# Rows and gate chain inside the attention stage, and early partial sums of three output tiles, in a hybrid decoder layer on eight cores

## The chip, the cores and the metric

The kernel runs on the 8 cores of one Trainium2 chip, and its time is the device time of the slowest core in microseconds. All cores run one program, in which each branches to the code of its own share of the tokens. Cores don't wait for each other.

## The reference, cut to what matters

One step of a hybrid layer for a prompt of 2,048 tokens and 8 sample groups of 8 tokens, model width 1,024:

```python
a = rms_norm(x, g_mix_pre);  z = a @ w_in
qk_pre, v_m, o_m, gates, q_a, k_a, v_a = split(z)
qk, new_conv = causal_conv(qk_pre, conv_buf, w_conv);  qk = silu(qk)
gates = gates + b_gates                       # 5 input and 5 forget gates
h_m, C, n, m = mlstm_chunkwise(q_m, k_m, v_m, gates[..., :5], log_sigmoid(gates[..., 5:]), C0, n0, m0)
h_m = sigmoid(o_m) * rms_norm(h_m, g_mh)      # 5 heads of 128
h_a = dilated_attention(q_a, k_a, v_a)        # 6 heads of 64
mix = concatenate([h_m, h_a]) @ w_out
x = x + rms_norm(mix, g_mix_post)
hf = rms_norm(x, g_ffn_pre)
x = x + rms_norm((silu(hf @ w_gate) * (hf @ w_up)) @ w_down, g_ffn_post)   # hidden 2816
```

It returns x of both groups, the new attention rows, and the new states C, n, m and the convolution's last rows. All is in float32.

## The kernel before, in words

**Shares.** A core owns 320 (cores 0 to 2), 256 (3, 4), 224, 192 or 160 (5, 6, 7) prompt tokens and 8 sample tokens; `mine` is own + 8 (328, 264, 232, 200, 168). Tokens lie in tiles of up to 128: `NO` own tiles (3 on cores 0 to 4, 2 on cores 5 to 7) and `NP` tiles before them ("pre"), which are recomputed for keys, values and the mlstm state. A core with fewer own tokens has more tokens before them.

**Weights.** Every product of weights is done as three bf16 matmuls with high and low parts (`three()`, L250, L251, L252), 8 k-tiles of 128, so 24 matmuls for a tile. The weights come as float32 in one stream of jobs (`Weights`): V_A, K_A, Q_A, V_M, V_M+1, O_M, O_M+1, HEADS to HEADS+4, OUT to OUT+2, FFN, DOWN. A job is loaded by SP in two halves into two raw buffers (L214), its high part is copied by ACT (`split_high`, L230), its low part is subtracted by DVE or POOL (`split_low`, L238), into one of two cut buffers; `w_high` and `w_split` count halves. A half of V_M has 1,536 elements in a partition, one of O_M 1,280, one of OUT and OUT+1 1,536.

**Stages.** `stage_projections`, `stage_attention`, `stage_mlstm` and `stage_mix_and_ffn` follow each other, with a barrier of all engines between (L196). Each engine's order is written out by hand in its block.

**Attention** has U = 18 units on cores 0 to 2 (three head pairs, three query tiles, two heads) and 12 on the others. For a unit u TensorE does `scores(u)` into one of two double banks `ps_s[u % 2]` (its last matmul, L663, adds the far scores), DVE `add(u)` (L768, bias and minimum), ACT the exponential (L720), DVE `scale(u)` (L774, L776), TensorE `turn(u)` (L676, transposes), ACT `high(u)` (L727), DVE `low_part(u)` (L782), TensorE `weigh(u)`. `far_scores` of two heads are kept by ACT `keep_far` (L739). At the end of a head pair ACT and DVE write the output (`output`, L732, L786). ACT and POOL also split V_M and V_M+1 here. The order on TensorE:

```python
far_scores(0); scores(0); scores(1); far_scores(1); scores(2); turn(0)
for u in range(U):
    turn(u + 1); weigh(u); scores(u + 3)     # and far_scores every second unit
```

and DVE's is `add(0), add(1), scale(0), low_part(0)`, then for each u `scale(u + 1)`, `add(u + 2)`, `low_part(u + 1)`.

**mLSTM, first half: rows.** A row is one token tile by one job: 24 matmuls into `ps_u[r % 2]`. Their order: V_M and V_M+1 of the own tiles (`own_value`), V_M and V_M+1 of the tiles before (`value`, `value_high`, `value_low`), O_M and O_M+1 of the own tiles (`output_gate`, ACT Tanh, L1184). Between the first rows TensorE does the gate chain: `gate_sums` (L982 and on, cumulated log forget gates), `gate_rows` (L997, transposes), `gate_back` (L1007, after DVE's L1401), each when DVE and ACT have done their part (softplus with ACT, L1173 to L1177; `log_gates` and `log_weights` with DVE, L1345 to L1377). The attention of the sample group (`SA_AT`) stands between rows as well.

**mLSTM, second half: units.** G + 6 steps g; in each TensorE does `unit(g)` (24 matmuls, keys or queries of a head), `turn_keys(g-3)` (L1072), `state(g-4)`, `own_scores(g-3)`, `own_products(g-4)` (L1114 to L1123) and `own_ends(g-6)` (L1134 to L1139), where they apply. From g = G on there is no unit any more: this is the tail, in which TensorE waits for DVE's steps (L1521, L1535, L1557, L1574). POOL splits the low part of OUT+1 at g = G+1 and G+2. The heads' output goes to `k.mix`, whose 8 k-tiles are 5 mlstm heads (0 to 4) and 3 head pairs of attention (5 to 7).

**Mix and FFN.** `project(e)` takes event e = (h, m): half h of the own tokens and output tile m of 8, 24 matmuls into a ring of six banks. ACT keeps square and value of it (`keep`, L1930, L1940), POOL adds the squares up (L2091, L2095), TensorE sums over partitions (L1830, L1833), and the inverse norm goes through DVE and TensorE (`inverse_rows`, L1840). ACT's order has the splits of FFN weights between the first keeps. POOL waits for the load of x (`x_in`) before its first sum.

## Time and profile before

| | us |
|---|---|
| three runs | 752.25, 757.1, 816.9 (median 757.1) |
| the profiled execution | 747.41 |
| its span on the slowest core, 7 | 745.6 |
| shortest core, 3 | 711.8 |
| TensorE busy on core 7 | 669.2 (90%) |
| VectorE, ScalarE, GpSimd busy on core 7 | 429.0, 293.6, 149.2 |

In the rows below PE is TensorE's matmuls, DVE VectorE, ACT ScalarE, POOL GpSimd, SP the queue that issues the DMAs. "<- X L776" names what ended a wait: line 776 on engine X; "PEq L196" is the barrier. PEclk is the mean granted clock of TensorE in a stretch, as a share of 2.4 GHz. A wait's three numbers are the total, how many there were, and the longest.

### The profile page before, as it was taken

How to read it: one execution, taken by the hardware profiler on the slowest of the kernel's cores; microseconds unless marked ns; L12 is line 12 of the kernel's file. 1: busy time of each engine (PE TensorE's matmuls, PEld its weight loads, DVE VectorE, ACT ScalarE, POOL GpSimd, SP SyncE). 2: the span in 40 equal slices, each digit the busy share in tenths (PEclk: the TensorE clock that was granted, in tenths of full speed). 3: DMA queues.
4: the chain of work that ended last, by engine and by line, in shares of the span. 5: the costliest groups of instructions: out<-in, count | busy, mean ns of one | idle time of the engine just before them, and what ended most of it. 6: DMA issues, size and time to landing. Idle time of an engine off the chain costs nothing. (4 is left out here: it accounts for less than half of the span.)

```text
span 745.6 us, 13982 instructions; the slowest of 8 cores (711.8 to 745.6 us)
## 1 busy us (share of the span) xinstructions
PE 669.2 (90%) x5732; PEld 486.0 (65%) x5732; DVE 429.0 (58%) x836; ACT 293.6 (39%) x540; POOL 149.2 (20%) x211
## 2 busy tenths in 40 slices
PE   0899989996999899999999899999984979999894
PEld 0455544565877556767885656566552969988894
DVE  3578823435456433122434768777873469999762
ACT  2556523213345221011223334343434446667550
POOL 0254520000111100000001121121404343443211
PEclk9999999999567799799999999999995869999998
DMA  6899723102131602000213010111112827889931
GB/s 171 253 312 307 242 61 91 62 10 89 56 128 43 200 3 84 2 0 2 72 35 111 33 57 12 57 49 49 54 43 73 320 57 237 251 286 312 302 143 38
DMA packets 27455, 87.76 MB, mean 118 GB/s; under 512 B 5773, under 2 KB 9174, under 8 KB 27168
## 3 DMA queue, kind: packets, MB, share of 16 engines
q1 hardware_dynamic: 26054, 81.46, 34.5%
q0 software_dynamic: 1328, 5.32, 2.4%
q8 instruction: 47, 0.77, 0.5%
q14 instruction: 26, 0.21, 0.1%
HBM read 82.75 MB, written 4.01 MB: 116 GB/s over the span
## 5 line engine op out<-in xcount | busy, mean ns | idle before, releaser
L238 DVE TENSOR_TENSOR share_f_w_cut<-share_f_w_raw,share_f_w_cut 128x1024 bf16<-128x1024 f32 (+1 forms) x60 | 89.5, 1532 | 14.4 <-ACT share_f_w_cut L230 14.4
L250 PE MATMUL share_m_ps_u<-share_w_cut,share_x_hi 128*128 128x384 bf16 (+7 forms) x304 | 92.8, 305 | 2.8 <-PEq L196 2.6
L251 PE MATMUL share_m_ps_u<-share_w_cut,share_x_hi 128*128 128x384 bf16 (+7 forms) x304 | 92.6, 305 | 0.0
L252 PE MATMUL share_m_ps_u<-share_w_cut,share_x_lo 128*128 128x384 bf16 (+7 forms) x304 | 92.5, 304 | 0.0
L250 PE MATMUL share_f_ps<-share_f_h_in,share_f_w_cut 128*128 128x168 bf16 x352 | 79.0, 241 | 7.4 <-DVE share_f_h_in L2014 3.8
L251 PE MATMUL share_f_ps<-share_f_h_in,share_f_w_cut 128*128 128x168 bf16 x352 | 79.0, 241 | 0.0
L252 PE MATMUL share_f_ps<-share_f_h_in,share_f_w_cut 128*128 128x168 bf16 x352 | 79.0, 241 | 0.0
L250 PE MATMUL share_m_ps_u<-share_x_hi,share_w_cut 128*128 128x512 bf16 (+3 forms) x240 | 75.9, 321 | 0.7 <-ACT share_m_o_gate L1184 0.7
L252 PE MATMUL share_m_ps_u<-share_x_hi,share_w_cut 128*128 128x512 bf16 (+3 forms) x240 | 75.8, 321 | 0.0
L251 PE MATMUL share_m_ps_u<-share_x_lo,share_w_cut 128*128 128x512 bf16 (+3 forms) x240 | 75.8, 321 | 0.0
L250 PE MATMUL share_p_ps_v<-share_w_cut,share_x_hi 128*128 128x394 bf16 (+2 forms) x136 | 47.0, 346 | 23.2 <-DVE share_w_cut L238 17.1
L230 ACT ACTIVATE share_f_w_cut<-share_f_w_raw 128x1024 bf16<-128x1024 f32 (+1 forms) x60 | 65.0, 1130 | 4.1 <-PE share_f_ps L252 4.1
L1499 DVE SCALAR_TENSOR_TENSOR hare_m_cache_then_chunks<-hare_m_cache_then_chunks,share_m_taps 128x512 f32<-128x512 f32 (+2 forms) x90 | 57.3, 637 | 8.1 <-ACT hare_m_cache_then_chunks L1226 5.8
L238 POOL TENSOR_TENSOR share_w_cut<-w_raw,share_w_cut 128x1024 bf16<-128x1024 f32 (+1 forms) x16 | 39.9, 2491 | 103.1 <-ACT share_w_cut L230 103.1
L1420 DVE TENSOR_TENSOR share_m_gates_then_own<-share_m_ps_u,share_m_w_r 128x384 f32<-128x384 f32 (+3 forms) x30 | 14.7, 491 | 78.0 <-PE share_m_ps_u L252 77.9
L1207 ACT ACTIVATE share_m_vw<-share_m_gates_then_own 128x384 bf16<-128x384 f32 (+3 forms) x30 | 14.2, 472 | 95.1 <-DVE share_m_gates_then_own L1420 95.1
L251 PE MATMUL share_p_ps_v<-share_w_cut,share_x_hi 128*128 128x394 bf16 (+2 forms) x136 | 46.6, 343 | 0.0
L252 PE MATMUL share_p_ps_v<-share_w_cut,share_x_lo 128*128 128x394 bf16 (+2 forms) x136 | 46.5, 342 | 0.0
L250 PE MATMUL share_p_ps_k<-share_x_hi,share_w_cut 128*128 128x512 bf16 (+2 forms) x144 | 45.3, 320 | 0.0
L251 PE MATMUL share_p_ps_k<-share_x_lo,share_w_cut 128*128 128x512 bf16 (+2 forms) x144 | 45.2, 320 | 0.0
L252 PE MATMUL share_p_ps_k<-share_x_hi,share_w_cut 128*128 128x512 bf16 (+2 forms) x144 | 45.2, 320 | 0.0
L250 PEld LDWEIGHTS share_f_ps<-share_f_h_in,share_f_w_cut 128*128 128x128 bf16 x352 | 34.9, 99 | 13.3 <-DVE share_f_w_cut L238 6.9
(323 smaller groups left out, 1665.2 us busy)
## 6 DMA issues: line engine op xcount, KB each, us to landing
share_f_w_raw<-in_weights SPq DMA_DIRECT2D x44, 512.0 KB, 5.2
share_f_w_raw<-in_weights SPq DMA_DIRECT2D x16, 704.0 KB, 6.2
share_p_x_tok_then_unit<-in_share_x_rows SPq DMA_DIRECT2D x15, 512.0 KB, 6.2
w_raw<-in_weights SPq DMA_DIRECT2D x10, 768.0 KB, 5.0
w_raw<-in_weights SPq DMA_DIRECT2D x14, 512.0 KB, 3.6
share_a_bias_then_probs<-in_share_bias SPq DMA_DIRECT2D x12, 379.0 KB, 3.2
share_p_x_raw<-in_share_x_turned SPq DMA_DIRECT2D x5, 512.0 KB, 7.5
x_first<-in_share_x_turned SPq DMA_DIRECT2D x5, 512.0 KB, 7.3
```

The costliest lines, as they stand in the source:

```text
L230: self.nc.scalar.activation(self.cut_of(j)[:, 0, half * n:half * n + n], buf[:, 0:n], ACT.Copy).then_inc(self.w_high, 1)
L238: (engine or self.nc.vector).tensor_tensor(cut[:, 1, half * n:half * n + n], self.raw(p)[0][:, 0:n], cut[:, 0, half * n:half * n + n], ALU ...
L250: pe.matmul(out, w_hi, x_hi, start=first, stop=False, skip_group_check=True)
L251: pe.matmul(out, w_hi, x_lo, start=False, stop=False, skip_group_check=True)
L252: return pe.matmul(out, w_lo, x_hi, start=False, stop=last, skip_group_check=True)
L1207: nc.scalar.activation(vw[0:n, 0, t, h0:h1, 0:HD_M], of, ACT.Copy).then_inc(v_high, 1)
L1420: nc.vector.tensor_tensor(to, of, w_r[0:n, t, h0:h1].unsqueeze(2).to_broadcast([n, h1 - h0, P]), ALU.mult).then_inc(vf_done, 1)
L1499: nc.vector.scalar_tensor_tensor(y[g % YS][:, 0:n], z[g % 2][:, i:i + n], taps[:, c, i:i + 1], y[g % YS][:, 0:n], ALU.mult, ALU.add).then_ ...
```

## The change

1. The jobs are ordered O_M, O_M+1, V_M, V_M+1. O_M is loaded at the end of the projections.
2. The own rows of O_M, O_M+1 and V_M (3 x NO of them) move into the attention stage, each cut into two half rows of 12 matmuls: four half rows in front of turn(0), the others behind `weigh(u)`, evenly over the units (1 a unit, 1.5 on cores 3 and 4; the first of these at u = 4, on cores 3 and 4 at u = 3). They write two banks `ps_u`, for which one of the two double banks of the scores goes: `scores(u)` waits for `add(u-1)`. ACT splits O_M first of all and copies each row out (`keep_row`); DVE subtracts O_M's low part before `add(0)`; POOL splits O_M+1, V_M and V_M+1.
3. The gate chain up to `log_weights` moves there too: `gate_sum` at u = 2, softplus at U/2, `log_gates` at U/2 + 1, TensorE's `gate_sums` at U - 3, `log_weights` after the last unit.
4. In the mlstm stage `gate_rows` comes first and `gate_back` after the rows of V_M+1; no O rows; the Tanh of all o_gate is done by ACT among the value rows.
5. On cores 3 to 7 `early_mix` computes in the tail 6 of the 8 k-tiles of output tiles 0, 1 and 2, for all own tokens (at g = G, G+1, G+3: 18 matmuls of `mine` columns), into banks that stay until the mix stage, where two k-tiles (6 matmuls an event) are added. They take 3 banks on cores 3 and 4, 2 on 5 and 6, 1 on core 7. The low part of OUT+1 is subtracted by DVE instead of POOL, on all cores.
6. In the mix stage the other events go round the banks that are left; `sums` and `inverse_rows` of the first half come later; POOL no longer waits for `x_in` before the first sums.

The diff, cut (buffers that share memory with others are left out):

```diff
+        self.per_bank = BANK // self.mine
+        self.early_mix = 0 if own == 320 else 3
...
-    V_A, K_A, Q_A, V_M, O_M, HEADS, OUT, FFN, DOWN = 0, 1, 2, 3, 5, 7, 12, 15, 15 + FF_TILES
+    V_A, K_A, Q_A, O_M, V_M, HEADS, OUT, FFN, DOWN = 0, 1, 2, 3, 5, 7, 12, 15, 15 + FF_TILES
+EARLY_TILES, LATE_TILES = (5, 6, 7, 0, 1, 2), (3, 4)
...
-    SPLITS = [1, 2, 8, 9]
+    U, PROBS, NT, FRONT = len(units), 3, sh.n_tiles, 4
+    rows = [(j, i) for j in (Weights.O_M, Weights.O_M + 1, Weights.V_M) for i in range(NO)]
+    PIECES = 2 * len(rows)
+    piece_at = lambda u: range(u * PIECES // U, (u + 1) * PIECES // U)
...
# attention, TensorE
-                    bank = ps_s[u % 2]
-                    if u >= 2:
-                        pe.wait_ge(s_added, u - 1)
+                    bank = ps_s
+                    if u >= 1:
+                        pe.wait_ge(s_added, u)
...
                 far_scores(0)
                 scores(0)
+                far_scores(1)
+                row_piece(0)
                 scores(1)
-                far_scores(1)
+                row_piece(1)
                 scores(2)
+                for q in range(2, FRONT):
+                    row_piece(q)
                 turn(0)
                 for u in range(U):
                     if u + 1 < U:
                         turn(u + 1)
                     weigh(u)
+                    for q in piece_at(u):
+                        if q >= FRONT:
+                            row_piece(q)
+                    if u == U - 3:
+                        gate_sums()
                     if u + 3 < U:
                         scores(u + 3)
...
# attention, ACT
+                k.split_high(act, Weights.O_M)
                 keep_far(0)
                 exponential(0)
                 keep_far(1)
                 exponential(1)
+                for r in range(FRONT // 2):
+                    keep_row(r)
                 high(0)
...
+                    for r in range(FRONT // 2, len(rows)):
+                        if last_unit(r) == u and u < U - 1:
+                            keep_row(r)
+                    if u == U // 2:
+                        softplus()
...
# attention, DVE
                 nc.vector.memset(ps_t[:, :], 0.0).then_inc(ps_zero, 1)
+                k.split_low(dve, Weights.O_M)
                 add(0)
...
+                    if u == 2:
+                        gate_sum()
+                    if u == U // 2 + 1:
+                        log_gates()
+                log_weights()
                 output(PAIRS - 1)
...
# mlstm
-    rows = [(Weights.V_M + half, NP + i) for half in range(2) for i in range(NO)]
+    rows = [(Weights.V_M + 1, NP + i) for i in range(NO)]
     rows += [(Weights.V_M + half, t) for half in range(2) for t in range(NP)]
-    rows += [(Weights.O_M + half, NP + i) for half in range(2) for i in range(NO)]
...
+                def early_mix(m):
+                    j, bank = Weights.OUT + m // 3, m // sh.per_bank
+                    hi, lo = k.cut(j)
+                    pe.wait_ge(k.w_split, 2 * j + 2)
+                    pe.wait_ge(h_low, 3 * NO)
...
+                    for i in EARLY_TILES:
+                        three(pe, k.late_banks[bank][:, to], hi[:, i, at], lo[:, i, at], k.mix[:, 0, i, :], k.mix[:, 1, i, :],
+                              i == EARLY_TILES[0] and m % sh.per_bank == 0, False)
+
+                early_mixes = {G: [0], G + 1: [1], G + 3: [2]} if sh.early_mix else {}
+                gate_rows()
                 for r in range(R):
                     row(r)
-                    if r == SUMS_AFTER:
-                        gate_sums()
-                    if r == SUMS_AFTER + 1:
-                        gate_rows()
-                    if r == SUMS_AFTER + 2:
+                    if r == NO:
                         gate_back()
...
                     if g < G:
                         unit(g)
+                    for part in early_mixes.get(g, []):
+                        early_mix(part)
                     if is_pre(g - 3):
                         turn_keys(g - 3)
...
+                    if g in (G + 1, G + 2):
+                        dve.wait_ge(k.w_split, 2 * Weights.OUT + 2)
+                        k.split_low(dve, Weights.OUT + 1, [g - G - 1])
...
# mix stage
+                    todo = LATE_TILES if is_early(e) else range(KT)
...
-                    if h and m == 1:
+                    if h and m == sh.early_mix + 1:
                         inverse_rows(0, h - 1)
-                    project(e, (0, h - 1) if h and m == 0 else None)
+                    project(e, (0, h - 1) if h and m == sh.early_mix else None)
...
-                pool.wait_ge(x_in, 16)
                 for m in range(KT - 1):
                     add_up(0, m)
```

## Rows read from the trace of the kernel before

**Rows 1.** Span and granted clock of each core
```profile
core 2: 740.7 us, clock 0.917
...
core 4: 743.1 us, clock 0.945
...
core 7: 745.6 us, clock 0.923
```

**Rows 2.** Windows of core 7: attention, tail (span, busy us of engines, PEclk, DMA)
```profile
174.80:246.30 71.50, 67.86 (x816) 55.31 (x816) 37.38 (x75) 30.52 (x60) 10.44 (x4) 0.68 0.31 93
...
548.00:574.30 26.30, 16.89 (x119) 11.98 (x117) 14.01 (x46) 11.49 (x31) 9.99 (x10) 0.70 0.16 47
```

**Rows 3.** Windows of core 7 inside the attention stage
```profile
187.00:214.00 27.00, 26.92 (x265) 21.64 (x263) 12.84 (x25) 11.06 (x21) 6.18 (x2) 0.50 0.20 59
...
231.00:241.00 10.00, 9.64 (x162) 7.69 (x162) 7.59 (x16) 7.51 (x15) 2.13 (x1) 1.00 0.13 40
```

**Rows 4.** Windows of core 4: attention, tail
```profile
143.70:205.90 62.20, 55.16 (x806) 43.55 (x816) 39.16 (x75) 32.74 (x61) 10.47 (x4) 0.95 0.38 116
...
470.00:500.20 30.20, 19.49 (x97) 13.64 (x94) 13.73 (x49) 13.35 (x41) 10.22 (x10) 0.62 0.14 41
```

**Rows 5.** Waits of PE of core 4, attention stage (us in total, times, longest)
```profile
PE share_a_ps_t L676 <- DVE share_a_bias_then_probs L776: 4.3, 3, 2.3
```

**Rows 6.** Waits of PE of core 7, attention stage
```profile
PE share_a_ps_t L676 <- DVE share_a_bias_then_probs L776: 3.4, 4, 2.3
```

**Rows 7.** Waits of PE of core 2, attention stage
```profile
PE share_a_ps_t L676 <- DVE share_a_bias_then_probs L776: 4.7, 4, 2.4
```

**Rows 8.** Groups of ACT of core 4, attention stage (busy, mean ns, idle before)
```profile
L230 ACT ACTIVATE share_w_cut<-w_raw 128x1536 bf16<-128x1536 f32 x2 | 3.0, 1476 | 0.0
```

**Rows 9.** Timeline of ACT of core 7, end of the O_M rows (start, length)
```profile
394.58 0.51 ACT L1184 ACTIVATE share_m_o_gate<-share_m_ps_u,share_m_half_rstd 128x320 f32<-128x320 f32 x1
397.74 0.52 ACT L1184 ACTIVATE share_m_o_gate<-share_m_ps_u,share_m_half_rstd 40x320 f32<-40x320 f32 x1 [2.65 <-PE share_m_ps_u L252]
```

**Rows 10.** Groups of DVE of core 4, attention stage
```profile
L768 DVE CUSTOM_DVE_ANT_0 share_a_bias_then_probs<-share_a_ps_s,share_a_bias_then_probs 128x812 f32<-128x812 f32 x12 | 12.4, 1033 | 8.5 <-PE share_a_ps_s L663 8.5
```

**Rows 11.** Timeline of DVE of core 4, end of the attention stage
```profile
207.07 1.23 DVE L786 TENSOR_TENSOR share_mix<-share_a_ps_o,share_mix 128x256 bf16<-128x256 f32 x1 [3.70 <-ACT share_mix L732]
209.18 0.07 DVE L1596 MEMSET share_m_v_own<- 128x15 f32 x1 [0.88 <-PEq L196]
```

**Rows 12.** Waits of PE of core 4, first rows of the mlstm stage
```profile
PE share_m_ps_u L250 <- PEq L196: 3.4, 1, 3.4
PE share_m_ps_n L1007 <- DVE share_m_diag L1401: 1.1, 1, 1.1
```

**Rows 13.** Waits of PE of core 7, first rows of the mlstm stage
```profile
PE share_m_ps_n L1007 <- DVE share_m_diag L1401: 1.0, 1, 1.0
PE share_m_ps_c L982 <- DVE share_m_gates_then_own L1353: 0.6, 1, 0.6
```

**Rows 14.** Waits of PE of core 7, end of the O_M rows
```profile
PE share_m_ps_u L250 <- ACT share_m_o_gate L1184: 0.7, 1, 0.7
```

**Rows 15.** Timeline of PE, core 4: first and last matmul of one unit
```profile
468.21 0.28 PE L250 MATMUL share_m_ps_u<-share_x_hi,share_w_cut 128*128 128x264 bf16 x1
...
470.79 0.28 PE L252 MATMUL share_m_ps_u<-share_x_hi,share_w_cut 128*128 128x264 bf16 x1
```

**Rows 16.** Waits of PE of core 4, tail
```profile
PE share_m_ps_t L1072 <- DVE e_m_sample_then_k_turned L1521: 3.8, 1, 3.8
...
PE share_m_ps_s L1114 <- DVE share_m_gates_then_own L1535: 2.0, 1, 2.0
```

**Rows 17.** Timeline of DVE of core 4, the tail's longest idle time
```profile
487.53 0.70 DVE L1529 TENSOR_TENSOR share_m_gates_then_own<-share_m_causal,share_m_ps_m 128x264 f32<-128x264 f32 x3 [4.51 <-PE share_m_ps_s L1101]
```

**Rows 18.** Waits of PE of core 4, mix stage
```profile
PE share_f_ps_r L1830 <- POOL share_f_acc L2095: 2.1, 2, 1.9
```

**Rows 19.** Timeline of ACT of core 4, third keep of the mix stage
```profile
513.43 0.27 ACT L1930 ACTIVATE share_f_sq<-share_f_ps 128x136 f32<-128x136 f32 x1
```

More of the change, by code:

```diff
@@ L598, in stage_attention @@
     units = [(pair, qt, a) for pair in range(PAIRS) for qt in range(len(sh.q_tiles)) for a in range(2)]
-    U, PROBS = len(units), 3
-    SPLITS = [1, 2, 8, 9]
+    U, PROBS, NT, FRONT = len(units), 3, sh.n_tiles, 4
+    NO, NP = sh.own_tiles, sh.pre_tiles
+    rows = [(j, i) for j in (Weights.O_M, Weights.O_M + 1, Weights.V_M) for i in range(NO)]
+    PIECES = 2 * len(rows)
+    piece_at = lambda u: range(u * PIECES // U, (u + 1) * PIECES // U)
+    first_unit = lambda r: next(u for u in range(U) if 2 * r < (u + 1) * PIECES // U)
+    last_unit = lambda r: next(u for u in range(U) if 2 * r + 2 <= (u + 1) * PIECES // U)
+    SPLITS = {Weights.O_M + 1: 1, Weights.V_M: last_unit(NO - 1) + 1, Weights.V_M + 1: last_unit(2 * NO - 1) + 1}
+    LOADS = {2: Weights.O_M + 1, 5: Weights.V_M, SPLITS[Weights.V_M] + 4: Weights.V_M + 1}
+    assert all(last_unit(r) < U for r in range(len(rows))) and SPLITS[Weights.V_M] + 4 < U
     NEAR_KEYS = NEAR + sh.own
@@ L637, in _, with row_piece @@
+                    if u == 4:
+                        for i in range(4):
+                            sp.dma_start(sums[i], d["sums"][i, :, :]).then_inc(sums_in, 16)
+                    if u in LOADS:
+                        k.load_weights(sp, LOADS[u])
+                k.load_weights(sp, Weights.HEADS)
             @block.tensor
             def _(pe):
+                def row_piece(q):
+                    r, half = divmod(q, 2)
+                    j, i = rows[r]
+                    s, n = sh.tiles[NP + i]
+                    hi, lo = k.cut(j)
+                    if not half:
+                        if i == 0:
+                            pe.wait_ge(k.w_split, 2 * j + 2)
+                        if r >= 2:
+                            pe.wait_ge(row_kept, r - 1)
+                    for c in range(half * KT // 2, (half + 1) * KT // 2):
+                        mm = three(pe, ps_u[r % 2][0:n, 0:Weights.COLS[j]], k.x_hi[:, c, s:s + n], k.x_lo[:, c, s:s + n], hi[:, c, :], lo[:, c, :],
+                                   c == 0, c == KT - 1)
+                    if half:
+                        mm.then_inc(row_ready, 1)
@@ L1605, in _ @@
                 nc.vector.memset(ps_m[:, :], 0.0).then_inc(sa_zero, 1)
-                for r in range(PRE_ROW, O_ROW):
+                for r in range(PRE_ROW, R):
                     value(r)
@@ L1746, in stage_mix_and_ffn @@
         diag = sb("f_diag", [P, TILES, P])
[L1747 removed]
+        ps = k.late_banks + [pb(f"f_ps{i}") for i in range(len(k.late_banks), BANKS)]
         ps_r = [pb(f"f_ps_r{i}") for i in range(2)]
@@ L1805, in free_bank @@
                 def free_bank(e):
-                    e -= BANKS
-                    if e < 0:
+                    before = [i for i in range(e) if bank_of(i) == bank_of(e) and not (is_early(e) and mix_events[i][0] == mix_events[e][0])]
+                    if not before:
                         return
+                    e = before[-1]
                     if e < MIX:
@@ L1934, in keep @@
                     e = n if norm == 0 else DOWN_AT + n
-                    of = bank(e)[:, cols_of(h)]
-                    act.wait_ge(ready, e + 1)
+                    of = place(e) if norm == 0 else bank(e)[:, cols_of(h)]
+                    act.wait_ge(ready, 1 + max(i for i in range(MIX) if mix_events[i][0] == h and bank_of(i) == bank_of(e)) if is_early(e) else e + 1)
                     square(norm, n, of)
```

340 lines of the change are left out of this document (186 added, 154 removed).

## The prediction

> **What bounds the kernel now.** I read the view of the cores first, because the time is that of the slowest core. Three cores lie within 5 us: core 7 with 745.6, core 4 with 743.1, core 2 with 740.7 [rows 1]. A change has to shorten all three, and each has other edits: core 2 gets only the attention part, cores 4 and 7 the tail part too. The profiled execution took 747.41 us around a span of 745.6.
>
> The windows come next. In the attention stage TensorE of core 7 is busy for 67.86 of 71.5 us, at a mean clock of 0.68 [rows 2]; core 4 takes 62.2 us for more columns at 0.95, and is busy for 55.16 [rows 4]. Core 7's loss is clock: from 187 to 214 us it was granted 0.50, the 1.2 GHz level, with 26.92 of 27 us busy and 265 instructions; from 231 to 241, at 2.4 GHz, 162 fit into 10 us [rows 3]. At that pace the 265 would take 16.4 us. In the tail of the mlstm stage core 4 is busy for 19.49 of 30.2 us at 0.62, core 7 for 16.89 of 26.3 at 0.70 [rows 2, 4]. So TensorE is the bound nearly everywhere, and the change can win only its idle time, which is short, and its clock.
>
> The waits name the idle time. In the attention stage it is the turn (L676) that waits for the scaled probabilities (L776): 4.3 us in 3 waits on core 4, 3.4 in 4 on core 7, 4.7 in 4 on core 2 [rows 5 to 7]. The longest of each (2.3, 2.3, 2.4) is that of turn(1), which needs scale(1), which DVE does behind low_part(0), which needs turn(0).
>
> **The change part by part, on core 4.** The work of TensorE stays the same; rows of weights move to where it waits.
>
> Middle of the attention stage. Eighteen half rows stand between the units. The first four go in ahead of turn(0), the next ones only from unit 3 on, so nothing stands between turn(0) and turn(1): the 2.3 us stay, and of the waits on L676 4.3 - 2.3 = 2.0 us go. **-2.0** (0 to -4.3).
>
> Head of the stage. ACT splits O_M before its first far tile, DVE before its first addition. A split of 1,536 elements took ACT 1.476 us [rows 8]; O_M has two halves of 1,280, by the ratio 1.23 each, 2.5 us. TensorE has far_scores(0), scores(0), far_scores(1) beside it; then four half rows fill the time. A row of 24 matmuls of 320 columns took 397.74 - 394.58 = 3.16 us [rows 9], so the four half rows are 6.3 us, which TensorE would do in any case. The chain to turn(0) is 2.5 plus DVE's last half later, less than the 6.3. I take **+1.0** (0 to +3.0, twice 1.476, where nothing covers it).
>
> Added waits. With one double bank scores(u) waits for add(u-1), 1.03 us [rows 10]; behind it on TensorE stand the far scores and the next turn. Twelve units take 62.2 us [rows 4], 5.2 each, and DVE issues add(u+2) before low_part(u+1), while TensorE is at turn(u+1), weigh(u) and a half row: 0. ACT gets nine row evacuations of about 0.51 us [rows 9], two more splits and softplus with its tables, in a stage where it is busy for 32.74 of 62.2 us; POOL six splits at 10.47 / 4 = 2.6 us instead of four, 15.7 of 62.2 us [rows 4]. They lie between the steps of the unit chain and may hold high(u) back; with DVE's sum of gates +0.5 (0 to +2.5). SP issues six small loads and the weight loads behind the bias loads of units 2 to 8; each bias is fetched up to three units ahead: 0 (0 to +1). **+0.5** for the three.
>
> End of the stage. DVE idles 3.70 us before its last output (L786), which ends at 208.30, and the barrier takes 0.88 more [rows 11]; TensorE waits 3.4 us [rows 12]. The chain of log weights, some 20 small operations for which I allow 3 us, goes into the 3.70; what doesn't fit is in the upper end of the range. The last two half rows run while ACT and DVE do the output, so what is left for TensorE is an evacuation of 0.51 and the 0.88: 3.4 - 1.5 = 1.9 us less. Then gate_rows stands first and waits for the clearing of a bank, about 0.5. **-1.4** (-1.9 to 0).
>
> Start of mlstm. Of the gate chain only rows, weights and back remain, with three rows in front of gate_back: the 1.1 us (L1007) go [rows 12]. On core 7 it is 1.0 + 0.6 (L1007, L982) [rows 13]. **-1.1** (0 to -1.6). The O_M rows at the end are gone, and with them the wait for the last tanh, 0.7 [rows 14], which I take from core 7 for core 4 too: **-0.7**. Tanh on ACT now stands beside value rows.
>
> Tail. A unit of 24 matmuls with 264 columns ran from 468.21 to 470.79 and the last one's 0.11: 2.7 us [rows 15]. A piece of 18 is 2.0 us at full clock, 4.0 at half. Three are added. The first stands before the wait of 3.8 (L1521), the third beside the one of 2.0 (L1535) [rows 16]; both waits are for DVE, whose chain the pieces don't lengthen, unless they hold back what TensorE gives it. The second has no wait of its own and delays turn_keys, state and own_scores by its length. So +2.0, and nothing for the others at full clock; but the tail is at 0.62, and more work there may bring it up: half the loss of 4.0 in the 30.2 us is 2. I take **-0.5** (-4 to +6.2). OUT+1's two low halves go to DVE: DVE idles 4.51 us in front of L1529 [rows 17]; two halves of 1,536 elements at ACT's 1.476 [rows 8] are 3.0. Hidden; without that cover +1.5 for the one that is in the way.
>
> Mix stage. Three tiles need 6 of 24 matmuls, 18 x 3 fewer, 6.1 us. That is the upper end. But the sums of the first half wait for POOL (L2095), 2.1 us [rows 18], and POOL for the third keep of ACT, which comes at 513.43 [rows 19], 13 us after the tail's end at 500.2: ACT's order puts splits of FFN weights, which are still being loaded, in front of it. Shorter matmuls don't bring those earlier. The second half (three tiles of 128 columns) can use its share, some 3 us; five events of the first ring through 3 banks instead of 6. **-3.0** (-6.1 to +1).
>
> Sum for core 4: -2.0 + 1.0 + 0.5 - 1.4 - 1.1 - 0.7 - 0.5 - 3.0 = -7.2, so 735.9.
>
> **Core 7 and core 2.** Core 7: turns -(3.4 - 2.3) = -1.1; head +1.0; added waits +0.5; end -1.0 (one half row at the end instead of two); start -1.6; O_M -0.7; tail -0.3 and mix -1.5 (its pieces have 168 columns of the 264, and it uses one bank for three tiles). Then the clock. Half rows of 320 columns come into a stage whose own matmuls are narrow, but the wait of 2.3 stays in front of the stretch that fell to 0.50, and the first units have no half rows. Full speed there would give 27 - 16.4 = 10.6, and another 3.8 in a second stretch; I take -4 (0 to -14.4). Sum -8.7: 736.9. Core 2: turns -(4.7 - 2.4) = -2.3, +1.0, +0.5, end -1.4, start -1.1, O_M -0.7 = -4.0: 736.7. All three come out within 1 us, so the slowest is 736.9, 8.7 less than 745.6. The execution would take 747.41 - 8.7 = 738.7; the median of the runs shown is 757.1, 1.3% above the profiled one, and I scale: 757.1 x 738.7 / 747.41 = 748.3, say 748.
>
> **Rivals.**
> A, the clock rises and every piece pays. Core 7 gains 14.4 instead of 4 and is out of it; core 4 gains 3 more in the mix stage and 3 in the tail; core 2 has only its turn(1) wait to win, 2.4: 734.3, and is then the slowest. -11.3, and 757.1 x 736.1 / 747.41 = 745.6. For it: the 0.50 of rows 3. Against: the wait of 2.3 stays.
> B, slower: the early pieces at half clock. If the tail stays at 0.5, pieces of 4.0 us put 0.2 + 4.0 + 2.0 = 6.2 on core 4's chain, and the mix stage, bound by ACT's keeps, returns nothing; the head costs 3.0. Core 4: 735.9 + 6.7 + 3.0 + 2.0 = 747.6, 2.0 over the slowest of before: 759. It decides from where tail and mix together cost 6.2: without their -3.5 core 4 stands at 739.4, and 745.6 - 739.4 = 6.2. For it: 0.62 in rows 4.
> C, the score bank serialises. Each score behind the first three stands for an addition, 1.03 us and its signals, 1.2. Core 2 has 18 units: 736.7 + 15 x 1.2 = 754.7, +9.1: 766. Against it: 5.2 us a unit, in which TensorE has other work. The Trainium skill has a rule on this side, in "Perfetto Trace Analysis", section "Matmuls": independent groups should rotate through different PSUM banks so that the evacuation of one runs beside the matmuls of the next. By that rule the change gives up what the two score buffers bought, and C is what it would cost; this trace, which has two buffers, can't decide it.
> D, waits are only moved. Core 7's clock stays (+4), its tail and mix give nothing (+1.8): 742.7, -2.9: 754.
>
> **How the numbers follow.** Forecast 0.55, A 0.12, B 0.07, C 0.05, D 0.21. The time is that of the forecast, 748. The bounds of the unlike terms added in squares give some 6 us either way, and medians of this kernel differ by as much (752.25 and 757.1): 738 to 760, which holds the forecast, A, D and half of B. A difference of 2%, 15 us, is about what can be told from no change. Faster than that is reached only by the half of A together with a clock gain of core 2, and by the edge of the forecast: 0.13. Slower by 2% would need C with the head and the tail at their upper ends: 0.03. Within: 0.84.
>
> **What the profile would show.** Right: on all three cores L676 keeps one wait of about 2.3 and loses the others; the gap at the barrier before mlstm is about 1.5 to 2; L1007 no longer waits; the tail of core 4 is as long as before though TensorE is busy for 6 us more; the first sums of the mix stage come no earlier relative to its start than 2 us. Wrong: core 7 with a clock above 0.9 in the attention stage (A); scores that wait for L768 (C); a tail over 5 us longer (B).

## Result, and the profile after

The changed kernel has a median of 741.06 us (10 runs, 736.45 to 832.55), the kernel before 749.79 (10 runs, the three shown ahead among them). In some executions the cores of one die are granted a lower clock and the time is some per cent longer; those runs are in these two medians, and are left out of every ratio, every later median and every table of cores. The ratio is 0.9895, 95% interval 0.9854 to 0.9936: 1.05% faster, less than the 2% that the forecast named as what can be told from no change, but with an interval clear of 1. The profiled execution has a span of 740.7 us, 4.9 less than before. On one chip, over 6 runs of the changed kernel and 16 of the kernel before, the medians of the cores' spans were:

```
core                    0      1      2      3      4      5      6      7
before (16 runs)     733.0  737.6  736.0  704.3  741.6  730.9  735.9  741.8
changed (6 runs)     723.4  728.2  725.9  696.3  730.6  716.6  714.8  734.8
difference            -9.6   -9.4  -10.1   -8.0  -11.0  -14.3  -21.1   -7.0
```

Before, cores 4 and 7 set the time about equally (core 7 was the slowest in 9 of the 16 runs, core 4 in 6); now core 7 does, which gained least. The spans in the profiled execution, to be read beside [rows 1]:

```profile
core 2: 729.9 us, clock 0.933
...
core 4: 737.6 us, clock 0.957
...
core 6: 739.1 us, clock 0.923
core 7: 740.7 us, clock 0.927
```

Core 6 is at 739.1 here and at 715.6 in the next profile of the same kernel; what differs is the clock (below). Over 11 runs its span goes from 712.0 to 739.1.

The waits of TensorE in the attention stage, core 4 and then core 7, answer to [rows 5, 6] (L676 is now L741, L776 is L883, L768 is L875):

```profile
PE share_a_ps_t L741 <- DVE share_a_bias_then_probs L883: 2.3, 1, 2.3
PE share_a_ps_o L253 <- DVE share_mix L930: 1.9, 2, 0.9
```

```profile
PE share_a_ps_t L741 <- DVE share_a_bias_then_probs L883: 3.0, 2, 2.3
PE share_a_ps_s L253 <- DVE share_a_low L875: 2.8, 1, 2.8
```

Core 4 keeps the one wait of 2.3 us, that of turn(1), and has lost the others; behind an output (L930) it waits 1.9 us, before 0.8. Core 7 keeps a second, shorter wait of the turns (3.0 us in 2, before 3.4 in 4) and has a new one, 2.8 us for an addition. Core 2 keeps 3.5 us in 3 of the turns' waits (before 4.7 in 4), and waits 2.3 us for an addition.

The windows of core 4: attention, tail, mix stage. The first two answer to [rows 4].

```profile
148.20:242.70 94.50, 88.71 (x1033) 65.73 (x1044) 47.31 (x100) 45.70 (x79) 15.77 (x7) 0.96 0.34 110
469.70:499.00 29.30, 20.82 (x141) 15.06 (x139) 15.99 (x50) 13.45 (x41) 4.03 (x8) 0.84 0.13 42
502.20:528.50 26.30, 21.67 (x290) 20.48 (x291) 14.74 (x29) 13.90 (x44) 11.92 (x18) 0.85 0.67 242
```

The attention stage got 32.3 us longer (62.2 to 94.5) and is busier, 88.71 of 94.5. The tail, counted from the end of the last unit, took 29.2 us before and takes 29.3, although TensorE does three pieces of 2.0 us more in it. The clock over the tail's window is 0.84, where it was 0.62. The mix stage, up to the first FFN matmul, took 31.5 us and takes 26.2.

The same of core 7, to be read beside [rows 2]:

```profile
173.20:267.90 94.70, 88.89 (x970) 68.09 (x970) 45.93 (x103) 41.98 (x76) 15.70 (x7) 0.77 0.34 106
544.90:567.60 22.70, 15.61 (x146) 12.62 (x146) 15.55 (x41) 10.52 (x27) 3.81 (x8) 0.92 0.22 55
570.80:594.90 24.10, 14.91 (x152) 14.27 (x153) 10.24 (x15) 10.12 (x25) 8.09 (x10) 0.71 0.73 247
```

Its attention stage is 94.7 us at a clock of 0.77; its tail fell from 24.3 to 22.7 us, its mix stage rose from 22.6 to 24.0 here and fell to 21.1 in the next profile.

The first ten microseconds of the mlstm stage on core 4, before and after:

```profile
209.10:219.10 10.00, 9.97 (x46) 5.33 (x47) 2.13 (x8) 2.65 (x5) 0.59 (x5) 0.73 0.81 250
```

```profile
244.80:254.80 10.00, 10.00 (x87) 7.79 (x88) 4.23 (x17) 1.41 (x3) 0.53 (x1) 1.00 0.75 237
```

Before, the stage began after an idle 3.4 us [rows 12] with a clock of 0.73; now it begins after 2.2 us (the waits of the changed kernel below) with 1.00. L1007 waits no more.

```profile
PE share_bank L1120 <- DVE share_bank L1451: 2.2, 1, 2.2
```

### The profile page after: what moved, and what is told of

The parts are those of the page before. It is cut to its first block and busy times, and to the rows that moved or that the text cites. A ratio compares the mean times of both kernels' runs of the same rounds, so it can differ in the third digit from the quotient of the medians.

```text
span 740.7 us, 13983 instructions; the slowest of 8 cores (692.7 to 740.7 us)
## 1 busy us (share of the span) xinstructions
PE 663.5 (90%) x5732; PEld 482.0 (65%) x5732; DVE 430.4 (58%) x833; ACT 294.9 (40%) x542; POOL 150.0 (20%) x212
## 5 line engine op out<-in xcount | busy, mean ns | idle before, releaser
L253 PE MATMUL share_bank<-share_w_cut,share_x_hi 128*128 128x256 bf16 (+4 forms) x256 | 77.9, 304 | 0.0
L254 PE MATMUL share_bank<-share_w_cut,share_x_hi 128*128 128x256 bf16 (+4 forms) x256 | 77.8, 304 | 0.0
L255 PE MATMUL share_bank<-share_w_cut,share_x_lo 128*128 128x256 bf16 (+4 forms) x256 | 77.6, 303 | 0.0
L253 PE MATMUL share_bank<-share_x_hi,share_w_cut 128*128 128x512 bf16 (+3 forms) x240 | 75.9, 321 | 0.0
L255 PE MATMUL share_bank<-share_x_hi,share_w_cut 128*128 128x512 bf16 (+3 forms) x240 | 75.8, 321 | 0.0
L254 PE MATMUL share_bank<-share_x_lo,share_w_cut 128*128 128x512 bf16 (+3 forms) x240 | 75.8, 321 | 0.0
L253 PE MATMUL share_p_ps_v<-share_w_cut,share_x_hi 128*128 128x394 bf16 (+2 forms) x136 | 47.0, 345 | 21.9 <-DVE share_w_cut L241 15.2
L241 POOL TENSOR_TENSOR share_w_cut<-w_raw,share_w_cut 128x1024 bf16<-128x1024 f32 (+2 forms) x16 | 38.9, 2429 | 110.3 <-ACT share_w_cut L233 110.3
L1502 DVE TENSOR_TENSOR share_m_gates_then_own<-share_bank,x_first 128x384 f32<-128x384 f32 (+3 forms) x30 | 14.7, 491 | 74.5 <-PE share_bank L255 74.4
L253 PE MATMUL share_p_ps_k<-share_x_hi,share_w_cut 128*128 128x512 bf16 (+2 forms) x144 | 45.3, 320 | 0.0
L253 PE MATMUL share_bank<-share_f_h_in,share_f_w_cut 128*128 128x168 bf16 x176 | 39.4, 240 | 6.2 <-DVE share_f_h_in L2112 3.8
L253 PE MATMUL share_f_ps<-share_f_h_in,share_f_w_cut 128*128 128x168 bf16 x176 | 39.6, 241 | 0.9 <-DVE share_f_w_cut L241 0.9
L1360 ACT ACTIVATE hare_m_cache_then_chunks<-hare_m_cache_then_chunks 128x512 f32<-128x512 f32 (+2 forms) x30 | 15.4, 513 | 61.0 <-DVE hare_m_cache_then_chunks L1581 61.0
L254 PE MATMUL share_f_ps<-share_f_h_in,share_f_w_cut 128*128 128x168 bf16 x176 | 39.6, 241 | 0.0
```

The costliest lines, as they stand in the source:

```text
L241: (engine or self.nc.vector).tensor_tensor(cut[:, 1, half * n:half * n + n], self.raw(p)[0][:, 0:n], cut[:, 0, half * n:half * n + n], ALU ...
L253: pe.matmul(out, w_hi, x_hi, start=first, stop=False, skip_group_check=True)
L254: pe.matmul(out, w_hi, x_lo, start=False, stop=False, skip_group_check=True)
L255: return pe.matmul(out, w_lo, x_hi, start=False, stop=last, skip_group_check=True)
L1360: nc.scalar.activation(z[g % 2][:, 0:n], y[g % YS][:, 0:n], ACT.Tanh, scale=1.0 if part_of(g) < 0 else 1.0 / K_SCALE).then_inc(tanh_done, 1)
L1502: nc.vector.tensor_tensor(to, of, w_r[0:n, t, h0:h1].unsqueeze(2).to_broadcast([n, h1 - h0, P]), ALU.mult).then_inc(vf_done, 1)
```

## The experiments

**The changed kernel again, without its tail part, with the wait of turn(1) filled, and with own banks.** Four kernels on one chip.

> The changed kernel itself, on the chip of the three runs beside it, so that they can be compared with it. Both theories expect what was measured: 0.99 of the kernel before (0.985 to 0.994). Core by core I expect core 7 about 739, core 4 about 734, and core 6 going back and forth between some 716 and 735.

Measured: ratio 0.988 (0.9838 to 0.9921), median 737.0 us, cores as in the table above. In its profile core 6's attention stage took 80.8 us at a clock of 0.96; in the profile shown first it took 98.1 at 0.74. The windows, first profile and then this one:

```profile
166.60:264.70 98.10, 93.36 (x970) 72.65 (x970) 47.61 (x104) 42.50 (x76) 15.73 (x7) 0.74 0.31 104
```

```profile
163.00:243.80 80.80, 74.03 (x970) 59.16 (x970) 47.43 (x104) 42.39 (x76) 15.76 (x7) 0.96 0.38 126
```

The same 970 matmuls, with 17 us between the two. No edit is behind that difference.

No early parts:

```diff
-        self.early_mix = 0 if own == 320 else 3
+        self.early_mix = 0
```

> The early parts of the output tiles are left out on all cores; the attention part stays. Theory: on core 4 they are free in the tail (29.2 us before, 29.3 after) and bring 5.3 us in the mix stage (31.5 to 26.2), so core 4's tail and mix together get 5 us longer again. On core 7 tail and mix together were 46.9 before and 46.7 after, so core 7, the slowest, doesn't change, and the kernel's time stays within 2 us of the changed kernel's. Rival: the tail part also brings up the clock on core 7 and carries a part of the gain; then core 7 and the kernel get 3 to 5 us longer without it.

Measured: ratio 0.9942 (0.9909 to 0.9975), median 741.0 us beside 737.0. Cores 4 to 7: 734.8, 723.6, 727.3 and 737.5, that is 4.2, 7.0, 12.5 and 2.7 longer than with the tail part; but core 1, which this edit doesn't touch, differs by 4.5 as well, so differences of single cores below some 4 us tell little. The windows tell more. Core 4's tail without the early parts:

```profile
463.50:492.10 28.60, 17.43 (x88) 12.38 (x86) 16.07 (x50) 13.43 (x41) 4.03 (x8) 0.64 0.14 43
```

28.6 us at 0.64, with 17.43 busy; with the parts 29.3 at 0.84, with 20.82 busy. So 6 us of added work cost 0.7 us of time: they went into the waits, and the clock was higher with them. The mix stage is 30.9 without them and 26.2 with them. The theory's 5 us on core 4 hold (4.0 in these windows). The kernel's time rose by 4.0 us, not by the 2 at most of the theory: by the ratios the tail part carries about half of the gain, 0.6 of 1.2%, though the two intervals still touch (0.9909 and 0.9921). Where core 7 would lose it isn't shown: its tail and mix stage together took 44.5 us without the parts and 46.7 and 43.8 with them, its mix stage 21.5 without them, and its median differs by less than that of core 1.

Both half rows into the wait:

```diff
-                for q in range(2, FRONT):
-                    row_piece(q)
                 turn(0)
+                for q in range(2, FRONT):
+                    row_piece(q)
...
-                for r in range(FRONT // 2):
-                    keep_row(r)
+                keep_row(0)
                 high(0)
+                keep_row(1)
```

> Half rows 2 and 3 go from before turn(0) to between turn(0) and turn(1), where TensorE waits 2.3 us on every core. Theory: the wait goes, and the stage gets 2.3 us shorter on every core; and as the half-clock stretch of cores 5 to 7 begins behind that wait, their clock rises too, core 7 gains 4 us or more in the stage, and the kernel gets 3 to 8 us faster than the changed one. Rival: the half clock comes from the narrow matmuls of the units themselves; then core 7's mean clock in the stage stays at 0.77 and the kernel gains 2.3 us and no more.

Measured: ratio 0.9816 (0.9778 to 0.9854), median 731.2 us. The waits of core 4 in the stage:

```profile
PE share_a_ps_f L253 <- PEq L199: 4.1, 1, 4.1
PE share_a_ps_o L253 <- DVE share_mix L930: 1.9, 2, 0.9
```

L741 is gone from the list. The stage took 91.4 us instead of 94.5, core 4's median fell by 2.4 us, core 7's by 6.7, with a clock of 0.83 in its stage instead of 0.75 and 0.77. Core 6's median rose by 4.4, core 1's stayed; the other cores' fell by 1.9 to 6.7.

Spans of single cores scatter too much to tell what the wait was worth, but the attention stage is the same code in several of these kernels, so more profiles can be laid side by side. Four have the wait: both of the changed kernel, the one without the tail part and the one with own banks. Three have it filled: this one, and two further down (the filled wait again, and early parts everywhere). The length of the attention stage in us, from TensorE's first instruction to its last (the windows shown elsewhere are up to 0.1 us longer):

| core | with the wait | wait filled |
|---|---|---|
| 3 | 94.7, 95.5, 94.3, 96.0 | 90.5, 90.9, 90.3 |
| 4 | 94.4, 94.4, 93.7, 94.4 | 91.3, 91.3, 91.1 |
| 5 | 93.1, 93.0, 87.6, 95.2 | 83.5, 84.6, 83.2 |
| 6 | 98.0, 80.7, 82.0, 97.8 | 81.2, 79.4, 77.6 |
| 7 | 94.7, 98.5, 86.7, 94.8 | 85.6, 83.6, 80.5 |

By the means the edit is worth 3 us on core 4 and 4.5 on core 3, but 8 on core 5 and 10 on core 7, without overlap; on core 6 the two sets overlap. One part of the program, on core 5, shows where most of its 8 us come from: from turn(1) to turn(3), in the changed kernel and with the wait filled.

```profile
174.40:190.10 15.70, 15.70 (x146) 12.57 (x146) 5.75 (x12) 5.39 (x10) 2.60 (x1) 0.52 0.27 79
```

```profile
169.00:178.20 9.20, 9.20 (x148) 7.66 (x146) 4.99 (x12) 5.80 (x11) 0.29 (x1) 1.00 0.45 119
```

The same matmuls take 15.7 us at 0.52 right behind the wait, and 9.2 at 1.00 without it. In all four profiles with the wait core 5's clock fell to the lower level behind it; in the three without it, it stayed up there. So the theory holds on core 5: the wait cost its own length and the clock of what followed. It is no fixed consequence: on core 6 the second profile of the changed kernel has the same wait and no fall behind it (80.8 us at 0.96), and on core 7 the profile of the filled wait still has 20.5 us at 0.50, some 23 us into the stage, while the two other filled profiles don't.

Own banks:

```diff
-        self.per_bank = BANK // self.mine
+        self.per_bank = 1
```

> Each of the three early tiles gets a bank of its own on cores 5 to 7 as well, instead of one bank for three tiles on core 7 and two on 5 and 6. Theory: on core 7 the keeps of the three early tiles all wait for the last matmul of the shared bank, and that is why its first sums wait 5.5 us for GpSimd and its mix stage got longer (22.6 to 24.0) where core 4's got shorter; with own banks the wait falls to 2 us and the mix stage to 20 us: core 7 and the kernel 3 to 4 us faster than the changed one. Rival: the wait comes from the DMA of x and of the FFN weights, which ScalarE's order puts between the keeps; then the mix stage of core 7 stays at 24, or gets longer, with three banks in the ring instead of five.

Measured: ratio 0.99 (0.9861 to 0.9939), no gain. The waits for GpSimd's sums on core 7, in the changed kernel's first profile and in its second:

```profile
PE share_f_ps_r L1926 <- POOL share_f_acc L2193: 5.5, 1, 5.5
```

```profile
PE share_f_ps_r L1926 <- POOL share_f_acc L2193: 2.7, 1, 2.7
```

5.5 us once and 2.7 us once, with the same shared bank; with own banks that wait is gone from the list, but TensorE then waits 2.0 us for a free bank of the ring (L253 for ScalarE's L2038), and the mix stage takes 21.5 us against 24.0 and 21.1. The theory of the shared bank falls; the rival, the landing of the loads, is left, but it wasn't tried by itself. In all nine other profiles in which the early tiles share the bank, core 7's mix stage takes 20.0 to 22.6 us; 24.0 was the exception.

**The kernel before again, thin rows, spread half rows, early parts everywhere.**

> The kernel before once more, for a second profile. Per-core medians of 16 undisturbed runs of it gave 733.0, 737.6, 736.0, 704.3, 741.6, 730.9, 735.9, 741.8; the profile of before had core 2 at 740.7 and core 7 at 745.6. I expect the same stage lengths on cores 0 to 4 within 2 us, except for the projections, and core 7's attention stage between 65 and 75 us depending on its clock (0.68 in the first profile).

Measured: core 7's attention stage 67.3 us at 0.74 (71.5 at 0.68 in the first profile), core 6's 74.2 at 0.66 (69.8 at 0.72), core 4's 63.6 (62.0), core 2's 92.7 (91.0). Cores 5 to 7 have the lowered clock before the change too, and it scatters there as well. The expectations held.

Thin rows leave out 18 of the 24 matmuls of every moved row:

```diff
-                    for c in range(half * KT // 2, (half + 1) * KT // 2):
+                    for c in ((KT - 1,) if half else (0,)):
```

> Of each moved row only the first and the last of the 8 k-tiles are multiplied (6 of 24 matmuls), so o_gate and a part of v are not the full sums: this leaves out 18 of 24 matmuls of every row. If the rows cost what they cost in the mlstm stage at 2.4 GHz (3.26 us for 320 columns, 3.9 for 384), core 4's stage gets 23 us shorter (94.4 to 71) and core 7's 15.6 (94.6 to 79). First theory, rows in the half-clock stretch cost up to double on cores 6 and 7: core 7 gets over 20 us shorter. Rival, the rows fill waits of TensorE: less than 20 on core 4, and less than 13 on core 7.

Measured, the attention stage of core 7 and of core 4:

```profile
172.80:261.90 89.10, 81.47 (x862) 63.79 (x862) 44.49 (x99) 42.08 (x76) 15.76 (x7) 0.63 0.34 112
```

```profile
147.30:226.40 79.10, 68.94 (x872) 52.58 (x882) 46.38 (x99) 45.30 (x79) 15.80 (x7) 0.90 0.41 131
```

Core 7: 5.6 us shorter (94.7 to 89.1), at a clock of 0.63. Core 4: 15.4 us shorter (94.5 to 79.1) for some 23 us of matmuls, at 0.90 instead of 0.96 and with 10.2 us idle instead of 5.8. The first theory, that the rows cost double on core 7, falls, and both numbers are as the rival has them: the rows replace waits and, on core 7, slow time. Core 5 doesn't fit it: it has as many rows as core 7, and got 15.4 us shorter (93.1 to 77.7) for the same 15.6 us of matmuls, at 0.85 in both. So what core 7 saved too little is its clock, 0.63 in this one profile.

Spread, against the filled wait (`keep_row(1)` of ACT moves along):

```diff
                 turn(0)
-                for q in range(2, FRONT):
-                    row_piece(q)
+                row_piece(2)
...
                     weigh(u)
+                    if u == 1:
+                        row_piece(3)
```

> Half row 2 goes between turn(0) and turn(1), half row 3 behind weigh(1), where cores 5 to 7 otherwise have only narrow matmuls. If what counts is that the wait of 2.3 us is covered, this covers 1.6 of it and comes out 0.7 us slower than with both half rows in the wait (0.9816 of before). If wide matmuls between the units keep the clock up, core 7's attention stage runs at over 0.85 on average, and core 7 gets 3 us or more faster than the 728.1 of that run, 725 or less.

Measured: ratio 0.9845 (0.9807 to 0.9883), core 7's median 730.7 us. Its stage ran at 0.88 in the profile, above the 0.85 of the theory, but core 7 didn't get down to 725. Against the kernel before on its own chip it gained 14.7 us, the filled wait 13.7 on another. The filled wait itself has 0.83, 0.90 and 0.94 on core 7. Inconclusive on the clock; nothing is won over filling the wait.

Early parts on all cores, and the filled wait:

```diff
-        self.early_mix = 0 if own == 320 else 3
+        self.early_mix = 3
```

> With both half rows in the wait, and the early parts of the output tiles on cores 0 to 2 too. Their tail is 31.8 us long and their mix stage 31.2; by core 4's 29.2 to 29.3 and 31.5 to 26.2 the tail stays and the mix stage gets 5 us shorter: cores 0 to 2 from 721, 728 and 723 to 716, 723 and 718. Cores 4 and 7 at 728 then set the time, so the kernel changes by 0 to -2 us against 731.2. Rival: the wider pieces (328 columns, 2.5 us) don't fit into the waits of these cores, their tail gets 3 us or more longer, and nothing is won.

Measured: ratio 0.9849 (0.9798 to 0.9899). Core 2's tail 32.2 us instead of 31.8, its mix stage 28.5 instead of 31.2: 2.3 us won in these windows, half of what core 4 gets and of the 5 expected. No gain in the kernel's time, which core 4 sets.

**Filled wait again, loads in halves, row first, doubled half rows.**

> The kernel with both half rows between turn(0) and turn(1) again, on another chip and beside the three below: 0.9816 of the kernel before at first, I expect 0.978 to 0.986, and cores 4 and 7 about 14 us faster than those of the kernel before.

Measured: ratio 0.983 (0.9776 to 0.9884). Cores 4 and 7 are 12.2 and 11.4 us below those of the kernel before (742.2 and 741.3), not quite the 14 expected.

The next one starts from a line of the profile that I hadn't looked for. The waits of VectorE of core 2 in the attention stage, before the change and after:

```profile
DVE share_a_bias_then_probs L768 <- DMA share_a_bias_then_probs<-in_share_bias: 2.5, 1, 2.5
```

```profile
DVE share_a_bias_then_probs L875 <- DMA share_a_bias_then_probs<-in_share_bias: 10.3, 2, 5.2
```

and the queue of SP of core 2, changed kernel (start, length of the group):

```profile
139.06 7.24 SPq L217 DMA_DIRECT2D w_raw<-in_weights  x2
146.34 1.52 SPq L655 DMA_DIRECT2D share_a_bias_then_probs<-in_share_bias  x3
```

Two halves of a weight load begin at 139.06; the second waits for its raw buffer, which GpSimd frees at 145.94, and three bias loads stand behind it until 146.34. VectorE is without work for 5.2 us, and TensorE loses 2.3 us of it in front of its scores. The edit issues each second half one bias load later (`load_weights` takes the halves as an argument):

```diff
                     if u in LOADS:
-                        k.load_weights(sp, LOADS[u])
+                        k.load_weights(sp, LOADS[u], [0])
+                    if u - 1 in LOADS:
+                        k.load_weights(sp, LOADS[u - 1], [1])
```

> On top of the filled wait, SP issues the second half of each weight load of the attention stage one unit later, behind the next bias load. Theory: SP waits for a raw buffer of the second half (from 139 to 146 us on core 2, until GpSimd has done its split) with the next three bias loads behind it, so VectorE stands still for 5.2 us on core 2 and twice 5.7 on core 7 until a bias has landed, and TensorE for 2.1 and 1.3 to 2.8 us before the scores. With this order VectorE's waits for a bias go, cores 0 to 2 get 2 us faster, cores 5 to 7 1 to 3, core 4 (where no such wait reaches TensorE) stays. The kernel gets 0 to 2 us faster, since core 4 then sets it. Rival: it is the transfers themselves that are slow when several are on the way (5 to 6 us each); then the waits only move and no core changes by over 1 us.

Measured: ratio 0.9776 (0.9687 to 0.9864). The wait for a bias is gone on core 2 and down to this on core 7, where it was 9.9 us in 2 waits:

```profile
DVE share_a_bias_then_probs L877 <- DMA share_a_bias_then_probs<-in_share_bias: 0.9, 2, 0.6
```

That answers the rival: had the transfers been slow, the waits would have moved and not gone (core 1 keeps 5.8 us of 14.3). TensorE's waits for an addition go with them, against the profile of the filled wait: 5.4 us to 0.6 on core 1, 0.6 to none on core 2, 2.8 to none on core 7, where the waits of the turns grew from 2.5 to 3.3. The next kernel has the same attention stage, so there are two profiles of it, beside the three of the filled wait. The stage's length:

| core | filled wait | and loads in halves |
|---|---|---|
| 0 | 122.4, 119.4, 119.7 | 116.0, 116.3 |
| 1 | 120.1, 124.8, 122.3 | 118.6, 118.7 |
| 2 | 120.0, 118.2, 117.9 | 119.0, 117.4 |
| 4 | 91.3, 91.3, 91.1 | 91.2, 91.4 |
| 5 | 83.5, 84.6, 83.2 | 82.0, 81.7 |
| 6 | 81.2, 79.4, 77.6 | 76.9, 77.5 |
| 7 | 85.6, 83.6, 80.5 | 80.5, 85.5 |

By the means cores 0, 1, 5 and 6 gain 2 to 4 us and core 4 nothing, as the theory has it. Core 2 gains next to nothing, against the 2 us expected, and core 7's two profiles, at 0.92 and 0.82, span those of the filled wait. (Cores 4 and 5 of the first of the two profiles were granted 0.87 in the mlstm stage, behind the stretch compared here.) The ratio rests on three runs; with 0.9776 this is the lowest, but its interval reaches to 0.9864 and doesn't separate it from the filled wait alone.

The first row ahead of gate_rows:

```diff
-                gate_rows()
                 for r in range(R):
                     row(r)
+                    if r == 0:
+                        gate_rows()
```

> As the last one, and the first row of the mlstm stage goes ahead of gate_rows. Theory: TensorE's 2.2 us (core 4) to 3.0 us (core 7) at the start of the stage are the barrier, about 1.3, and the clearing of a bank (L1451), about 0.9 to 1.6, which a row of 2.7 us covers: every core 1 us faster, the kernel too. Rival: gate_back, now only two (cores 5 to 7: one) rows behind gate_rows, has to wait for VectorE's chain of 3.7 us again, as L1007 did before for 1.1: cores 5 to 7 get no faster, or 1 us slower.

Measured: ratio 0.978 (0.9711 to 0.9848). On core 4 TensorE waits 1.5 us at the start of the stage and nowhere behind it:

```profile
PE share_bank L253 <- PEq L199: 1.5, 1, 1.5
```

So the clearing of the bank was 0.7 of the 2.2 us. On core 7, where the rival expected VectorE's chain to come back, TensorE waits 2.3 us at the start (before 3.0) and nowhere behind it either. 0.7 us is too little for the ratio to show.

Doubled half rows:

```diff
-                    for c in range(half * KT // 2, (half + 1) * KT // 2):
+                    for c in [*range(KT // 2)] * (2 - half) if not half else range(KT // 2, KT):
```

> The changed kernel, in which the first 12 matmuls of each moved row are done twice (the second time from zero): 9 x 1.63 to 1.95 = 15.7 us more TensorE work at 2.4 GHz on cores 0 to 4, 10.4 on cores 5 to 7. With a quarter of the matmuls instead of all, core 7's clock in the stage fell from 0.77 to 0.63 and the stage got only 5.6 us shorter where 15.6 us of work had gone. Theory, wide matmuls keep up the clock: here core 7's clock in the stage rises to over 0.85 and it gets less than 8 us slower than the changed kernel's, while core 4, which is at 0.96 already, gets 13 to 16 us slower. Rival, the clock is a matter of chance and the added work costs its time: core 7 gets 10 to 14 us slower.

Measured, the attention stages of cores 7, 6 and 4:

```profile
177.50:272.60 95.10, 89.42 (x1042) 68.83 (x1042) 47.17 (x105) 41.80 (x76) 15.69 (x7) 0.89 0.33 106
```

```profile
161.40:267.20 105.80, 101.23 (x1042) 79.53 (x1042) 47.70 (x104) 42.51 (x76) 15.73 (x7) 0.78 0.30 96
```

```profile
142.70:252.20 109.50, 105.20 (x1152) 75.29 (x1152) 47.26 (x100) 45.61 (x79) 15.78 (x7) 0.97 0.29 95
```

It took 748.87 and 753.84 us. Core 4 pays the full price, 15.0 us (94.5 to 109.5). Core 7 pays next to nothing: 95.1 us beside 94.7 and 98.5, at 0.89, with 10 us more work. Core 6 had 0.78 and took 105.8 beside 98.1 at 0.74 and 80.8 at 0.96, so on it the clock didn't rise. Core 5 is like core 7: 93.3 us at 0.96, beside 93.1 and 93.0 at 0.85. On core 7 the row count and the clock went together in three kernels (0.63, 0.77 and 0.75, 0.89), but with the full rows other profiles have 0.80 and 0.84, and core 6 shows that it isn't dependable.

## Why the prediction was right, and where it was not

The sign and the size came out: 748 of 757.1 is 0.988, measured 0.9895. Part of that is luck. The cores were to gain 7.2 (core 4), 8.7 (core 7) and 4.0 us (core 2) and to end within 1 us of each other; by the medians they gained 11.0, 7.0 and 10.1. The sum stood on terms that missed in both directions, and on core 7, which sets the time, a gain of 4 from the clock was counted that didn't come.

- Middle of the stage, -2.0 and the 2.3 us at turn(1): as forecast on core 4. On core 7 the turns' waits fell by 0.4 us, not 1.1, and on core 2 by 1.2, not 2.3. The 2.3 us are what the changed kernel left lying, and filling them brought 3 us on core 4, 8 on core 5 and 10 on core 7.
- Head of the stage, +1.0: there was none on core 4. turn(0) begins 13.3 us after the stage's first matmul (161.49 - 148.19) with 6.5 us of half rows in between, 6.8 without them; before it was 7.7.
- Added waits, +0.5, of which SP 0 (0 to +1): this step failed. I went through what is queued behind each waiting instruction on ACT, DVE and TensorE, and for SP only counted that a bias is fetched up to three units ahead. The weight load in front of it waits for GpSimd, and that costs DVE 10.3 us (before 2.5) and TensorE 2.3 on core 2, 2.8 on core 7.
- End and start of the stages, -1.4 and -1.1: 3.4 and 1.1 became 2.2 and nothing, -2.3 for both against -2.5. The clock in the first ten microseconds, 0.73 to 1.00, was not in the sum; at 0.73 ten microseconds hold 7.3 of full speed, so it is worth 2.7 us there.
- Tail, -0.5 (-4 to +6.2): +0.1 on core 4, -1.6 on core 7. The reason given for the middle of the range, that more work may bring the clock up, is what happened on core 4: 0.62 to 0.84. On core 7 the early parts don't account for it: without them its tail takes 23.0 us.
- Mix stage, -3.0: -5.3 on core 4. As forecast, the first half hangs on ACT: the third keep comes 8.9 us after the stage's first matmul (511.13 - 502.2; before 513.43 - 503.6 = 9.8), the first sums 16.0 us after it (before 15.8). But by then three tiles of the second half are through as well, and from the first sums to the first FFN matmul it is 10.2 us instead of 15.7. I gave the second half some 3 us of that; it was all of the 5.5. On core 7 -1.5 was forecast, +1.4 and -1.5 were seen, and without the early parts -1.1 (21.5 us): no run shows that they bring anything there.
- Core 7's clock, -4: it didn't come; this is the term that failed on the core that sets the time. The stage took 71.5 and 67.3 us before and 94.7 and 98.5 after, 27 us more for 20 us of rows (4 of 3.16 and, by the ratio of the columns, 2 of 3.8). Length times one minus the clock, which is what the clock cost, was 22.9 and 17.5 us before and 21.8 and 24.6 after: on average some 3 us more, with 3 to 5 us between two profiles of one kernel, where 4 less were forecast. On cores 4 and 5 the stage grew by 31.5 and 19.3 us, for 30 and 20 us of rows; that core 7's rows cost 7 us more than they did in the mlstm stage is why it gained least. What they gave back is the mlstm stage: 325.4 to 296.8.
- Core 2, -4.0: -10.1 in the medians. From the start of attention to the end of the last unit it is 314.1 to 307.3 us, 6.8; the tail and the mix stage are the same. The missing 3 lie before the attention stage, whose start came at 111.6 and 108.2 before and 107.9 and 105.1 after. The O_M load that replaced V_M's there is smaller, but no run here separates this from scatter: it stays open.

Of the rivals, A didn't come: core 7's clock stayed at 0.77, core 6's went both ways. The reason that the prediction gives against it, that the wait of 2.3 stays, is borne out: with the wait filled core 7 ran at 0.83, 0.90 and 0.94. B is refuted by the tail windows. C, one bank for the scores, asked for waits at each unit. Its sign, scores that wait for an addition, is there once on core 7 (2.8 us) and once on core 2 (2.3), but it comes from the late bias: with the bias loads in time both are gone. The rule of the Trainium skill ("Perfetto Trace Analysis", section "Matmuls") that independent groups should rotate through PSUM banks didn't decide here: on core 4, with one score bank, TensorE has no wait for an addition in the attention stage. D, on core 7, describes the clock and the mix stage better than the forecast does, and misses the tail (-1.6) and what the mlstm stage gave back; it gave 754 where the kernel before has 757.1, a ratio of 0.996.

## What to carry to other kernels

When work moves to another stage, follow each of its DMAs through the issuing queue: what does it wait for, and which urgent load stands behind it. A wait of TensorE can cost twice, its own length and the lower clock of what follows (9.2 us became 15.7 on core 5 here), so read the granted clock of the stretch behind each wait, before and after, not only the busy share. And before moving work to fill gaps, list the longest gaps: the largest one inside the attention stage, 2.3 to 2.4 us on every core read, was two lines away from the work that could fill it.

## What the hardware did that I had not expected

- One kernel, one core: 80.8 us and 98.1 us for the same 970 matmuls, with a granted clock of 0.96 and 0.74. Such a stage can't be judged from one profile.
- From turn(1) to turn(3) core 5 took 15.7 us at 0.52 behind a wait of 2.3 us, and 9.2 at 1.00 with the wait filled. The fall came in each of four profiles with the wait on core 5, and not in each on core 6.
- 10 us of added matmuls on core 7 cost 0.4 us against one profile and saved 3.4 against the other (0.89 instead of 0.77 and 0.75); on core 4, at 0.96, 15.7 us cost 15.0.
- 6 us of added matmuls in core 4's tail cost 0.7 us (28.6 to 29.3), with the clock at 0.84 instead of 0.64.
